# One stream of sixteen tiles through the norm chain, in a fixed fine order, ahead of constants and key weights

### What does this kernel compute?

```python
def rms_norm(x, gain):
    y = x * lax.rsqrt(jnp.mean(x * x, axis=-1, keepdims=True) + EPS)
    return y * gain

h = rms_norm(x, g_pre_mix)                    # (4, 2048, 2048)
proj = h @ w_in                               # q, k (512 wide), v, og (1024), a_lr (16), conv, gates
# gated linear attention, 4 heads, chunks of 64 tokens
log_a = log_sigmoid(a_lr @ w_alpha_up + b_alpha_up) / 16
b = cumsum(log_a within the chunk)
u_c = einsum('bnshd,bnshv->bnhdv', k * exp(b_last - b), v)
state = exp(b_last) * state + u_c             # runs over the whole sequence of 2048
...
x += rms_norm(mix @ w_mix_out); x += rms_norm(swiglu(rms_norm(x))); x += rms_norm(sigmoid(rms_norm(x) @ w_pg) * (p @ w_pp))
```

### What was edited?

Prefix tiles 0 to 7 and own tiles 8 to 15 become one stream with four input slots instead of three. Its steps and those of the prefix's attention are written as words in one string, and issued in exactly that order. `ident` and the gains are loaded first, then two tiles, the gate's small matrix, two more tiles; the other constants come late. The key weights are stored by head and come as four transfers, that start when tile 1 has landed. The keys are computed in two blocks of 256 tokens each. `hT` no longer takes the place of `hTp`; `GT` and `w_q` take it instead, so that `w_q` is loaded ahead of the `GT` blocks, and `w_v` before it. The `alr` of the own tokens and the first decay lie among the `GT` blocks. Banks are four and four instead of three and five in this part. ScalarE is given one tiny operation at the start.

```diff
-    hTp_r = M.take_at(B0 + 49152, 32768, BF16, ...)
-    xst = Stage("xst", 3, 8192, F32)
-    for i in order[:3]:
-        p_load(i)
-    wkb = wfixed(wk_r, "wk", w_k)
+    act(stats[:, 7, 3:4], ones[:, 0:1], AF.Square, [onesb], [stb[7]])
+    t_load(0)
+    t_load(1)
+    const_in(waug[0:33, :], waug_d, "lda", ab0)
+    t_load(2)
+    t_load(3)
+    for h in range(4):
+        P.dma("pool", f"wf_wk{h}", lambda e, h=h: e.dma_start(out=wk_r.ap[:, h * 2048:(h + 1) * 2048], in_=w_k[h], ...),
+              reads=[xin[1][1]], writes=[wkb[h]])
...
+    def t_norm(n):
+        i, xn, xnb = t_xn(n)
+        norm_xn(i, *xin[n], xn, xnb)
+        if n + 4 < 16:
+            t_load(n + 4)
+    def keys(n, part):
+        h, half = n % 4, 1 - n // 4
+        if part == 0:
+            kbk[n] = heads.next()
+        bk, bb = kbk[n]
+        t0 = half * 512 + part * 256
+        mm(bk[:, part * 256:(part + 1) * 256], bb, [(wk[:, h, k, :], hTp[:, k, t0:t0 + 256]) for k in range(16)],
+           [wkb[h], hTpb[t0 // 128:t0 // 128 + 2]], first=(part == 0))
+    def weights(n):
+        M.drop(hTp_r)
+        late["GT"] = M.take_at(hTp_r.lo, 16384, BF16, ...)
+        late["wq"] = M.take_at(hTp_r.lo + 16384, 16384, BF16)
+        late["wqb"] = wfixed(late["wq"], "wq", w_q)
...
-    prefix_half(1, 4, between_b)
-    for i in range(3):
-        o_load(i)
-    prefix_half(0, 0, lambda h: None)
-    for c in range(16):
-        ...
-    wqb = wfixed(wq_r, "wq", w_q)
-    alr(0, hT, hTb)
-    alr(1, hT, hTb)
-    load_v(0)
+    # S sum of squares, X scale (and load of n+4), T transposes, V empty into hTp or hT; a, b key blocks;
+    # L alr of the prefix; z, c, e its decays; k, f decayed keys and their transposes; C late constants;
+    # v load w_v; W load w_q; G product; A alr of the own; D first decay; E, H small
+    ORDER = """S0 X0 S1 S2 X1 T0 S3 V0 T1 X2 V1 T2 S4 X3 a0 a1 V2 X4 S5 T3 a2 V3 T4 V4 S6 L0 b1 X5 T5 V5 S7 X6 H z0
+        X7 c0 z1 a3 c1 T6 e0 z2 z3 V6 b2 T7 V7 c3 c2 S8 b0 S9 X8 b3 k0 e2 e1 L1 T8 V8 S10 z4 f0 a4 X9 T9 S11 C
+        e3 z5 k1 b4 k2 f2 V9 f1 a5 X10 T10 c4 e4 k3 a6 b6 X11 k4 z6 b5 c5 V10 c6 f3 e5 z7 T11 f4 k5 S12 V11 a7
+        b7 f5 c7 v e6 X12 e7 A0 k6 k7 f6 T12 f7 W S13 E V12 D0 G0 G1 S14 G2 X13 X14 G3 G4 G5 G6 T14 V14 T13 D1
+        G7 S15 V13 G8 D2 G9 G10 X15 G11 G12 T15 G13 V15 G14 A1 G15 D3"""
+    for word in ORDER.split():
+        DO[word[0]](int(word[1:] or 0))
+    load_o(0)
```

More of the change, by code:

```diff
@@ L253, in build_program @@
     w_q = din("w_q", [128, 8192])
-    w_k = din("w_k", [128, 8192])
+    w_k = din("w_k", [4, 128, 2048])
     w_v = din("w_v", [2, 128, 8192])
@@ L375, in transposes @@
             P.emit("pe", lambda e, j=j, a=a: e.transpose(out=ptv[:, j * 128:(j + 1) * 128], in_=a, identity=ident),
[L376 removed]
+                   reads=list(reads) + [tb0] if j == 0 else (), writes=[bb] if j == 0 else (), inc=(j == n - 1))
         return ptv
@@ L381, in rstd_ops, with const_in, late_consts @@
         act(st[:, 2:3], st[:, 1:2], AF.Exp, [sb], [sb], scale=-0.5)
[L384 to L389, removed]
+    tb0, ab0 = Buf("ident and gains"), Buf("waug")
+    def const_in(dst, src, sem, b):
+        P.dma("sp", sem, lambda e: e.dma_start(out=dst, in_=src), partw=[b])
+    const_in(ident, ident_d, "ldi", tb0)
+    const_in(gcol, gcol_d.rearrange("p (a b) -> p a b", a=3), "ldi", tb0)
     P.emit("dve", lambda e: e.memset(ones, 1.0), writes=[onesb])
     P.emit("dve", lambda e: e.memset(uh, 0.0), writes=[uhb])
[L394 to L414, removed]
+    def late_consts():
+        const_in(mfr, mfr_d.rearrange("p (a b) -> p a b", a=2), "ldc", cb)
+        const_in(convw, convw_d.rearrange("p (a b) -> p a b", a=8), "ldc", cb)
+        const_in(cmask, cm_d, "ldc", cb)
+        const_in(hgb, hg_d[0].partition_broadcast(128), "ldc", cb)
     def norm_stat(i, x, xbuf, xn, xnb):
@@ L435, in norm_ev @@
             tt(hT[:, half * 8:(half + 1) * 8, :], ptv.rearrange("p (k t) -> p k t", k=8),
-               gcol[:, gi, half * 8:(half + 1) * 8].unsqueeze(2).to_broadcast([128, 8, 128]), ALU.mult, [bb, cb], partw=[hTb])
-    hTp_r = M.take_at(B0 + 49152, 32768, BF16, "p (k t) -> p k t", k=16)
-    xst = Stage("xst", 3, 8192, F32)
[L441 to L449, removed]
+               gcol[:, gi, half * 8:(half + 1) * 8].unsqueeze(2).to_broadcast([128, 8, 128]), ALU.mult, [bb, tb0], partw=[hTb])
+    def slot_at(lo, nbytes, dt=F32):
+        r = Region(ring_lo + lo, ring_lo + lo + nbytes, M.view(ring_lo + lo, nbytes, dt), {})
+        b = r.buf("ring slot")
+        ring["live"].append((lo, lo + nbytes, b))
+        return r, b
@@ new lines, in build_program @@
+    hTp_r = M.take_at(B0 + 5632, 32768, BF16, "p (k t) -> p k t", k=16)
+    hT_r = M.take_at(B0 + 49152, 32768, BF16, "p (k t) -> p k t", k=16)
+    wk_r = M.take_at(B0 + 81920, 16384, BF16)
+    xst_r = [M.take_at(B0 + 98304 + 8192 * j, 8192) for j in range(3)]
+    xst_b = [r.buf(f"xst{j}") for j, r in enumerate(xst_r)]
+    r_, b_ = slot_at(16384, 8192)
+    xst_r, xst_b = xst_r + [r_], xst_b + [b_]
+    xnp_r = [M.take_at(B0 + 122880 + 4096 * i, 4096, BF16) for i in range(8)]
+    xnpb = [r.buf(f"xnp{i}") for i, r in enumerate(xnp_r)]
@@ L450, in build_program @@
+    xno_r, xno_b = zip(*[slot_at(28672 + 4096 * j, 4096, BF16) for j in range(2)])
+    kdp_r = M.take_at(B0 + 38400, 8192, BF16, "p (i c) -> p i c", i=8)
     kdp = kdp_r.ap
     kdpb = [kdp_r.buf(f"kdp{i}") for i in range(8)]
-    aug = aug_r.ap
-    order = [4, 5, 6, 7, 0, 1, 2, 3]
[L455 to L464, removed]
@@ L466, in build_program @@
-    for i in order[:3]:
-        p_load(i)
-    wkb = wfixed(wk_r, "wk", w_k)
-    walb = wfixed(wal_r, "wal", w_alr)
-    wk = k3(wk_r.ap, 16)
+    ep_r = [M.take_at(B0 + 155648 + 2048 * j, 2048) for j in range(6)]
+    epb = [r.buf(f"ep{j}") for j, r in enumerate(ep_r)]
+    kdT_r = [M.take_at(B0 + 167936 + 1024 * j, 1024, BF16) for j in range(2)]
+    kdTb = [r.buf(f"kdT{j}") for j, r in enumerate(kdT_r)]
+    aug_r = M.take_at(B0 + 169984, 4096)
+    aug = aug_r.ap
+    augb = [aug_r.buf("aug0"), aug_r.buf("aug1")]
@@ new lines, in build_program, with t_load @@
+    wal_r = M.take_at(B0 + 174080, 512, BF16)
+    hTp, hT = hTp_r.ap, hT_r.ap
+    hTpb = [hTp_r.buf(f"hTp{i}") for i in range(8)]
+    hTb = [hT_r.buf(f"hT{i}") for i in range(8)]
+    heads = Banks([0, 1, 2, 3])
+    other = Banks([4, 5, 6, 7])
+    order = [4, 5, 6, 7, 0, 1, 2, 3]
+    xin, tps = {}, {}
+    def t_load(n):
+        j = n % 4
+        src, i = (xp_d, order[n]) if n < 8 else (x_d, n - 8)
+        ap, b = xst_r[j].ap, xst_b[j]
+        P.dma("sp", f"ldx{j}", lambda e: e.dma_start(out=ap, in_=src[i * 128:(i + 1) * 128, :]), writes=[b])
+        xin[n] = (ap, b)
@@ new lines, in t_xn, with t_stat, t_flip, t_evict @@
+    def t_xn(n):
+        if n < 8:
+            return order[n], xnp_r[order[n]].ap, xnpb[order[n]]
+        return n - 8, xno_r[n % 2].ap, xno_b[n % 2]
+    def t_stat(n):
+        i, xn, xnb = t_xn(n)
+        norm_stat(i, *xin[n], xn, xnb)
+    def t_norm(n):
+        i, xn, xnb = t_xn(n)
+        norm_xn(i, *xin[n], xn, xnb)
+        if n + 4 < 16:
+            t_load(n + 4)
+    def t_flip(n):
+        _, xn, xnb = t_xn(n)
+        tps[n] = norm_tp(other, xn, xnb)
+    def t_evict(n):
+        i = t_xn(n)[0]
+        h, b = (hTp, hTpb) if n < 8 else (hT, hTb)
+        norm_ev(tps.pop(n), 0, h[:, :, i * 128:(i + 1) * 128], b[i])
@@ new lines, in build_program @@
+    act(stats[:, 7, 3:4], ones[:, 0:1], AF.Square, [onesb], [stb[7]])
[4 more added lines that the diff above has]
+    t_load(3)
+    wkb = []
+    wk = wk_r.ap.rearrange("p (h k c) -> p h k c", h=4, k=16)
+    for h in range(4):
+        wkb.append(wk_r.buf(f"wk{h}"))
+        P.dma("pool", f"wf_wk{h}", lambda e, h=h: e.dma_start(out=wk_r.ap[:, h * 2048:(h + 1) * 2048], in_=w_k[h], max_dma_last_dim=8192), reads=[xin[1][1]], writes=[wkb[h]])
+        if h == 0:
+            walb = wfixed(wal_r, "wal", w_alr)
@@ L473, in build_program, with alr @@
     P.emit("dve", lambda e: e.memset(aug[32:33, :], 1.0), writes=augb)
[L475 to L492, removed]
+    def alr(half, hTx, hTxb, pool):
         ts = slice(half * 512, (half + 1) * 512)
-        bk, bb = dense.next()
+        bk, bb = pool.next()
         mm(bk[0:16, :], bb, [(wal[:, k, :], hTx[:, k, ts]) for k in range(16)], [walb, hTxb[half * 4:half * 4 + 4]])
@@ L501, in softplus @@
         bk, bb = pool.next()
-        mm(bk[:, :], bb, [(waug[0:33, h * 128:(h + 1) * 128], aug[0:33, half * 512:(half + 1) * 512])], [augb[half], cb])
+        mm(bk[:, :], bb, [(waug[0:33, h * 128:(h + 1) * 128], aug[0:33, half * 512:(half + 1) * 512])], [augb[half], ab0])
         act(sp, bk[:, :], AF.Exp, [bb], [spb], scale=-1.0)
@@ L508, in scan @@
                reads=reads, writes=writes)
[L510 to L560, removed]
-    prefix_half(1, 4, between_b)
```

(173 more changed lines are left out.)

### What does the profiler show before the change?

How to read it: one execution, slowest core, us unless ns; L and a number is a source line. 1 busy time by engine, 2 the same in 40 slices (tenths; PEclk the granted TensorE clock), 3 DMA queues, 4 the chain that set the end, 5 groups by cost and what they waited for, 6 DMA issues and landing times.

```text
span 2114.8 us, 25306 instructions; the slowest of 8 cores (2099.0 to 2114.8 us)
## 1 busy us (share of the span) xinstructions
PE 1992.9 (94%) x9745; PEld 923.2 (44%) x9936; DVE 581.6 (27%) x903; ACT 473.0 (22%) x981; POOL 145.9 (7%) x170
## 2 busy tenths in 40 slices
PE   2897999999999999999899999999999999999896
PEld 1343444444444444444444444444444444444342
DVE  3463666533311121214511011011011011015416
ACT  2462444300011111114600010100000010014655
POOL 0000111100000000000000000000000000000133
PEclk9998999999999999999999999999999999999998
DMA  8146040644544445365954444444443434455453
GB/s 211 60 120 100 1 80 1 109 72 67 83 69 81 75 75 82 62 146 152 232 88 73 81 85 85 95 70 77 80 80 68 87 71 74 87 130 118 94 90 160
DMA packets 49747, 194.19 MB, mean 92 GB/s; under 512 B 3259, under 2 KB 4667, under 8 KB 43612
## 3 DMA queue, kind: packets, MB, share of 16 engines
q0 software_dynamic: 38640, 137.44, 38.2%
q1 hardware_dynamic: 10988, 55.13, 7.7%
HBM read 313.20 MB, written 16.78 MB: 156 GB/s over the span
## 4 chain that ended last, share of the span: by engine, by line
PE 86%; DMA 5%; DVE 3%; ACT 2%; issue 2%; SPq 0%; DVEq 0%; ACTq 0%; POOL 0%; POOLq 0%
PE bank L367 85%; ACT arena L355 2%; DMA arena<-w_v 1%; DMA arena<-xp 1%; DMA arena<-w_ffu 1%; DVE arena L358 1%; PE bank L375 1%; DVE arena L361 1%; DMA arena<-w_ple 1%; DMA arena<-w_mix 1%; DVE arena L507 1%; DVE arena L421 0%; SPq L388 0%; DVE arena L768 0%; DVE arena L1045 0%
## 5 line engine op out<-in xcount | busy, mean ns | idle before, releaser
L367 PE MATMUL bank<-arena 128*128 128x512 bf16 (+3 forms) x9089 | 1954.8, 373 | 58.3 <-DVE arena L358 14.3
L367 PEld LDWEIGHTS bank<-arena 128*128 128x128 bf16 (+2 forms) x9280 | 881.2, 99 | 1107.6 <-issue 99.5
L358 DVE TENSOR_TENSOR arena<-bank,arena 128x512 f32<-128x512 f32 (+4 forms) x432 | 313.2, 738 | 1351.5 <-PE bank L367 1154.0
L355 ACT ACTIVATE arena<-bank 128x512 f32<-128x512 f32 (+7 forms) x400 | 222.4, 563 | 1504.5 <-PE bank L367 1106.3
L355 ACT ACTIVATE arena<-arena 128x1 f32<-128x1 f32 (+4 forms) x392 | 215.1, 564 | 67.3 <-DVE arena L1021 13.0
L375 PE MATMUL bank<-arena 128*128 128x128 bf16 x656 | 52.3, 231 | 44.9 <-DVE arena L421 39.3
L361 DVE SCALAR_TENSOR_TENSOR arena<-arena 128x512 f32<-128x512 f32 (+3 forms) x73 | 88.8, 1221 | 7.2 <-ACT arena L355 2.3
L343 POOL DMA_DIRECT2D arena<-w_ffu x44 | 31.5, 715 | 605.3 <-PE bank L367 418.8
L375 PEld LDWEIGHTS bank<-arena 128*128 128x128 bf16 x656 | 44.2, 104 | 64.8 <-issue 54.3
L1344 POOL TENSOR_TENSOR arena<-arena 128x512 f32<-128x512 f32 x31 | 46.2, 1492 | 89.1 <-DVE arena L358 45.7
L361 DVE SCALAR_TENSOR_TENSOR arena<-bank,arena 128x256 bf16<-128x256 f32 (+1 forms) x56 | 31.9, 570 | 45.7 <-ACT arena L355 25.4
(11 more groups left out here) (28 smaller groups left out, 70.6 us busy)
## 6 DMA issues: line engine op xcount, KB each, us to landing
arena<-w_ffu POOLq DMA_DIRECT2D x44, 1024.0 KB, 8.3
arena<-w_gate POOLq DMA_DIRECT2D x16, 1536.0 KB, 13.0
arena<-w_fd POOLq DMA_DIRECT2D x16, 1408.0 KB, 9.7
arena<-x SPq DMA_DIRECT2D x16, 1024.0 KB, 6.3
arena<-w_conv POOLq DMA_DIRECT2D x8, 1536.0 KB, 13.5
arena<-xp SPq DMA_DIRECT2D x8, 1024.0 KB, 7.1
arena<-w_mix POOLq DMA_DIRECT2D x4, 2048.0 KB, 16.2
x1s<-arena SPq DMA_DIRECT2D x8, 1024.0 KB, 10.9
```

Of the source, the lines that this page charges most:

```text
L355: P.emit("act", lambda e: e.activation(out=out, in_=in_, func=func, **kw), reads=reads, writes=writes, partw=partw)
L358: P.emit("dve", lambda e: e.tensor_tensor(out=out, in0=in0, in1=in1, op=op), reads=reads, writes=writes, partw=partw)
L367: P.emit("pe", lambda e, l=l, r=r, j=j: e.matmul(out_ap, lhsT=l, rhs=r, start=(start and j == 0), stop=(stop and j == n - 1)), reads=reads ...
```

### How long did it take before?

| | |
|---|---|
| median of three runs | 2118.31 us |
| the profiled execution, its own time | 2116.36 us |
| its span on the slowest core (core 2) | 2114.8 us |
| spans of the eight cores | 2099.0 to 2114.8 us |
| TensorE matmul busy over the span | 1992.9 us (94%) |
| VectorE, ScalarE, GpSimd busy over the span | 581.6, 473.0, 145.9 us |
| TensorE, VectorE, ScalarE busy in 0 to 160 us | 108.0, 74.8, 70.5 us |
| granted clock of TensorE: 40 to 60, 60 to 80, 80 to 160, 160 to 200 us | 0.91, 0.83, 1.00, 0.83 |
| x and xp tiles, each 1,024 KB, median from issue to landing | 6.3 and 7.1 us |
| key weights w_k, 2,048 KB, from issue to landing | 18.6 us |

### What was predicted before the run?

The prediction took TensorE in the opening to be bound by arrivals. Gains of 17 + 12 + 6 + 3 = 38 us, less about 3 for new stalls, gave 35 us and a time of 2083 us, range 2066 to 2102 us.

### Faster or slower?

The edit saved 1.3% of the run time.

The kernel after takes 2090.2 us (median), the one before 2118.1 us beside it: a ratio of 0.9865 with a 95% interval of 0.9842 to 0.9887, or 28 us less. The profiled execution took 2090.4 us, its slowest core (core 5) 2088.8 us. Executions in which the cores of a die ran at a visibly lower granted clock are left out of all ratios and of the times of the experiments; the two medians above include one such execution each, and would be 2090.0 and 2118.0 us without it.

What follows compares the result with a forecast made beforehand.

Steps and rivals of the forecast that it cites:

- the opening's gain reaches the end: From the attention steps on, TensorE is nearly always busy, so the first 180 us's gains should reach the end almost whole.
- The sum of 35 us: Opening, total gain: 17 (start), 12 (query and value waits), 6 (other waits), 3 (slow first part), less about 3 (new stalls).
- First transposes near 14 us, 17 us gained: Kernel start: first tile shares engines with one other, lands near 9 us; transposes start near 14 instead of 30.85 us.
- Query and value waits go, 12 us: TensorE's waits for query and value weights vanish, 12 us, since both transfers are issued a product stage earlier.
- Key blocks of 256 tokens change little: Prefix keys: 256-token blocks do the same columns with twice the instructions and change little.
- Less about 3 us for new stalls: Opening: VectorE's and ScalarE's in-order queues now and then hold a ready block; about 3 us off the gain.
- The slow first part shrinks by 2 to 4 us: First transposes, where 16 take 1.87 us against 1.05 later: this slow part shrinks by 2 to 4 us.
- The strongest way to the other side: Opening: tiles, key quarters, value weights meet on transfer engines; late tiles hold ready matmuls; gain lost and more, 2125 us.

### Why was the prediction right in its time and wrong in its parts?

The forecast was 2083 us in a range of 2066 to 2102 us; 2090.2 us was measured. The direction and the view that the opening's gain reaches the end were right: the first query block is emptied 27.8 us earlier and the kernel ends 28 us earlier. The sum of 35 us was not made up of the right parts, and that the time still lay in the range is in part luck: a gain reckoned too high met others reckoned too low.

- **The main cause of the gain**, as far as parts were undone one by one, is that the query weights are loaded ahead of the product, so that TensorE runs into the query block without a stop: with them held until the product was done, the kernel took 2109.6 us instead of 2090.2, and 19.4 of the 28 us were lost. With key blocks of 512 tokens it took 2100.6 us, 10.4 us more. With the constants and key weights first again it took 2091.1 us, 0.9 us more, but this also let tile 5 come earlier (see the next point). These do not add up exactly, since one wait can hide another. Counted on the traces up to the first query block, the first wait is 17.5 us shorter, the other waits 6.7 and the busy time 3.0; that count tells where the time went, not which part of the change brought it. What the interleaving of the norm chain, the fourth input slot, the new split of the banks and ScalarE's small operation at the start give by themselves was not measured.
- **"First transposes near 14 us, 17 us gained": the time was right, the gain was too large.** They came at 13.48 us on the slowest core, and the first tile was in by 9.24 us, when ScalarE began on it, near the 9 us expected. The step that failed is to carry the whole earlier start to the end. The clean comparison is of two kernels that both load the value weights late and do not hold tile 5 back for the key transfers (the point on stalls says how they did): with the tiles first it took 2082.2 us, with constants and keys first 2079.6 us, although its first transposes came 16 us later. It made up for the start with shorter waits afterwards (4.0 us against 16.2) and less busy time (104.5 against 107.7). Where the value weights are loaded early, and tile 5 is again not held back, the same change cost 10.6 us (2091.1 against 2080.5), but it also issued the value weights 12 us sooner. What the early start is worth in the kernel after itself, where tile 5 is held back, no run shows; in neither pair was it 17 us.
- **"Query and value waits go, 12 us": right, and more.** Both rows are gone from the list of waits. Holding the query weights brought back one wait of 19.04 us, so in the new order their early load is worth about 20 us. In the old order the wait was only 8.8 us, since other matmuls ran during the transfer.
- **"Key blocks of 256 tokens change little": wrong.** I looked at what the blocks cost, and not at when they can run. A block of 256 can run with two tiles in, and fills waits at 26 to 36 us. Undone, it cost 10.4 us.
- **"Less about 3 us for new stalls": too small, for a cause that the diff showed.** One hole, two waits of 10.33 and 4.57 us, opened at 42 to 59 us. Two things were shown to make it. The value weights have a late place in the order, but a place in the order holds nothing back; GpSimd's queue had no wait ahead of them, and issued them at 17.28 us. And the key transfers are entered as readers of tile 1, which holds back tile 5, and tiles 6 and 7 behind it. With the value weights put behind the query weights alone, the kernel took 2074.4 and 2078.6 us; with the slot freed alone, 2080.5 us; with both, 2082.2 us, so they are not added. This hole was worth 10 to 14 us where the forecast took off 3 for all new stalls, enough to turn a time below the forecast into one 7 us above it. A third thing was foreseen and not tested: the fixed order held ready work, as ScalarE copied the result of `alr` at 58.00 us, some 16 us after its matmuls had ended, because the sum of squares of tile 6 stood ahead of it.
- **"The slow first part shrinks by 2 to 4 us": the size was about right, the place was not.** TensorE's busy time up to the first query block fell by 3.0 us, but the first transposes still take 1.86 us. The granted clock fell in the hole (0.68 over 40 to 60 us, 0.50 over its second half), and the 20 matmuls behind it took 7.28 us where the next 20 took 3.83. The page "TensorE: Matmul & The Clock Gate" of the Trainium skill, in "What's actually happening", says that the clock has only two levels, half and full. The trace agrees: over stretches of 5 us the granted clock reads 0.50 from 50 to 65 us and 1.00 before 45 and after 70 us, with 0.72 and 0.73 only in the stretches where it changes.
- **The strongest way to the other side named the right mechanism,** tiles, keys and value weights meeting on the transfer engines, but made it large enough to lose everything; it took 10 to 14 us. The Trainium skill's page "DMA: Bandwidth & Descriptors", in "Issuing engines are not separate DMA queues", says that transfers started by SyncE and GpSimd run on the same engines and interleave. The trace agrees: tile 6, issued by SyncE, was on its way for 17.9 us beside the value weights that GpSimd had issued, and for 9.9 us once these were loaded late.

What bounds the opening was not shown to the end. Three kernels reach the first query block within 2 us of each other: value weights late (137.4 us), the same with the slot freed (136.5 us), and that again with constants and keys first (138.5 us), with first transposes at about 13.4 us in the first two and at 29.5 us in the third. This fits a bound set by when tiles and keys have arrived. But in the first of them the transfer engines were busy for only 0.14 of 35 to 40 us, so it is not bytes alone. Other bytes or another order of keys and tiles were not tried.

### What carries over to other kernels?

An earlier first instruction is worth only what the transfers behind it allow (here between nothing and 10.6 us of 17): add up what must have landed before the engine can run without stopping, and put the late start against that, not against zero. In a program whose queues run by themselves, a load's late place in the text does not hold it back; look in the trace for when it was issued, and give a load that would take bandwidth too soon something to wait for, but not an entry that holds another buffer. Smaller blocks that can start on half of their inputs are judged by which waits they fill. And when an entry in the code does two jobs, as here the entry as readers that timed the keys and held a slot, undoing it undoes both: compare with a kernel that differs in one of them.
